# Light experts of a mixture-of-experts layer: w2 one block later instead of two, and the gate copy and the rounding copy exchanged between ScalarE and VectorE

## The chip, the cores and the metric

One NeuronCore of one Trainium2 chip runs the whole kernel. The metric is the device time of one launch in microseconds; the time of a kernel is the median of its runs. Beside the runs there is one profiled execution, whose trace is read here.

## What is computed

An encoder of two layers over 256 tokens of width 1024, in float32. Each layer mixes tokens (latent attention, a spatial gating branch, attention to a memory) and then channels. The channel mixer of the first layer is dense; that of the second is a top-2-of-8 mixture of experts, and the change lies there alone:

```python
def swiglu(h, w1, w3, w2):
    return (jax.nn.silu(h @ w1) * (h @ w3)) @ w2

def moe_swiglu(h, w_router, w1, w3, w2):
    logits = (h @ w_router).astype(jnp.float32)
    top_v, top_i = lax.top_k(logits, TOP_K)          # TOP_K = 2
    wts = jax.nn.softmax(top_v, axis=-1)
    combine = jnp.sum(jax.nn.one_hot(top_i, N_EXPERTS, dtype=jnp.float32) * wts[..., None], axis=-2)
    out = jnp.zeros_like(h)
    for e in range(N_EXPERTS):                       # 8 experts
        out = out + combine[..., e:e + 1] * swiglu(h, w1[e], w3[e], w2[e])
    return out
```

Per expert w1 and w3 are 1024 x 3584 and w2 is 3584 x 1024.

## The kernel before

**Weights in two parts.** TensorE multiplies operands of the type `float32r`, a rounded float32. To keep precision every weight W is split: ScalarE writes `whi`, W rounded (an ACTIVATE Copy from float32 to `float32r`, L1736), and VectorE writes `wlo` = W - whi (L2366). An activation is split in the same way. A product is then hi·hi + lo·hi + hi·lo, three matmuls.

**Pieces.** The weights of the experts come in pieces of 1 MB (128 partitions x 2048 floats), two for each block of w1, w3 and w2. SyncE's queue loads them into seven staging buffers `raw` (`load_item` waits until the `wlo` of seven pieces before is written). `whi` and `wlo` have three slots each (`SPLIT`): piece n can be cast only when TensorE has finished the products of piece n - 3. The list `e_items` gives the order of the pieces. Every engine follows it: `e_hi(end)` on ScalarE casts, `e_lo(end)` on VectorE splits all pieces up to `end`. `e_room(phase, kind, n)` gives that end: all pieces whose slot is free before the product named (for instance `e1` of a block) is complete. So the order of the work is written out by hand, and each engine runs its own list in order. ScalarE and VectorE call these two functions at matching places between their other work.

**Phases and blocks.** The eight experts are run in eight phases, sorted by load at run time, with the roles `"HLHLHLHH"`. A heavy phase (H) takes 128 token slots. A light phase (L: 1, 3 and 5) takes 64, and puts the high part of its rows in slots 0 to 63 and the low part in slots 64 to 127 of one operand, so that hi·hi and lo·hi are one matmul: two matmuls where a heavy phase has three. The hidden width of 3584 is run in seven blocks (`NM`) of 512. TensorE's list for block b is `up` of w1 into bank 0 (`e1`), `hidden_T` of block b-1 into bank 2 (`eT`), `up` of w3 into bank 1 (`e3`), and a `down` with w2 into banks 4 and 5 (`ey`). At the change of phase, block 0's `up` of the next phase stands around `hidden_T` of the last block, and `down` of the last block behind them.

**A heavy block.** ScalarE writes silu(e1) to `silu_m` (`e_silu`), VectorE multiplies it with e3 into `g32_m` (`hidden`), TensorE transposes that (`hidden_T`), ScalarE rounds the result (`hidden_hi`), VectorE takes the rest (`hidden_lo`), and `down(b-1)` uses both parts.

**A light block.** Here the high and low halves must be added before the silu. ScalarE copies e1 to `silu_m` (`e_silu`, L1744) and e3 to `g32_m` (`copy_gate`, L1754). `hidden_T` multiplies both with a folding matrix (L1212, 16 short matmuls into `eT`). ScalarE takes the silu of the first half of `eT` into `silu_t` (`silu_folded`, L1749). VectorE does the rest in `gated`: the multiply with the second half into `gated_t` (L2384), the rounding copy into the high slots of `gated_m` (L2387), and the subtract into the low slots (L2389). `down` waits for the semaphore `g_lo` of that subtract and, in a light phase, runs two blocks late: w2 of block b-2 in block b, none in block 1, and two blocks' worth at the end of the phase (`tail_items`).

**Order on the two engines in a light phase.** ScalarE in block b: casts up to `e_room(e1)`, up to `e_room(eT)`, `silu_folded(b-1)`, `e_silu(b)`, casts up to `e_room(e3)`, `copy_gate(b)`. VectorE: splits up to `e_room(e1)`, up to `e_room(e3)`, `gated(b-1)`. In block 6 the rows of the next phase are split too (`rows_hi_part` on ScalarE, `rows_lo` on VectorE, L2412). The result of a light phase is folded in block 1 of the next (`fold_result`, L1248, `store_result`).

Of the kernel before, what the change touches and what calls it, by code (L numbers as in the profile page):

```python
# [43 lines left out]
LIGHT = 64  # L44
# [202 lines left out]
def build(nc, x, mem, positions, g_mix, w_in, g_q, g_kv, w_uq, w_uk, w_uv, g_sg, w_s, b_s, g_mem,  # L247
# [31 lines left out]
    with ExitStack() as ctx:  # L279
# [284 lines left out]
            return w[0, :, b, half, :, :, :][e, :, :, :].rearrange("k p c -> p k c")  # L564


        def is_light(phase):
            return phase != "over" and light[phase]

        def halves(p, *blocks):  # L570
            return [(p, kind, b, half) for kind, b in blocks for half in range(2)]

# [1 line left out]
            return halves(p, ("w1", 0), ("w3", 0))  # L574

        def mid_items(p):
            lag = 2 if is_light(p) else 1
            return [i for b in range(1, NM)
                    for i in halves(p, ("w1", b), ("w3", b), *([("w2", b - lag)] if b >= lag else []))]

        def tail_items(p):
            return halves(p, *([("w2", NM - 2)] if is_light(p) else []), ("w2", NM - 1))

        e_items = head_items(0)
        for p in range(NE):
            e_items += mid_items(p) + (head_items(p + 1) if p < LAST else []) + tail_items(p)
        N_E = len(e_items)
        PER_E = N_E // NE
        HEAD = len(head_items(0))
# [117 lines left out]
        def _(pe):  # L707
# [461 lines left out]
            def e_part(tile, ready, n, j):  # L1169
# [2 lines left out]
                k = 2 if e_items[n][1] == "w2" else 4  # L1172
                return tile[:, (E0 + n) % SPLIT, :].rearrange("p (k c) -> p k c", k=k)

            def up(phase, kind, b_, j=0, rows=None):

                name = {"w1": "e1", "w3": "e3"}[kind]
                b = claim((phase, name, b_), j)
                for half in range(2):
                    n = nth_item[phase, kind, b_, half]  # L1180
                    w = e_part(whi, hi_ready, n, j)
                    if is_light(phase):
                        order = [(k, 0) for k in range(4)]
                    elif phase == 0 and b_ == 0:
                        order = [(k, a) for a in range(2) for k in range(4)]
                    else:
                        order = [(k, a) for k in range(4) for a in range(2)]
                    if rows is not None and phase != 0:
                        rows(half)
                    for k, a in order:  # L1190
                        if rows is not None and phase == 0 and k == 0:
                            rows(half) if a else pe.wait_ge(rows_hi, half + 1)
                        nc.tensor.matmul(b[:, :], hselT[a][:, half, tok(k)], w[:, k, :],  # L1193
                                         start=(half + k + a == 0), stop=False)
                    w = e_part(wlo, lo_ready, n, j)
                    for k in range(4):
                        ins = nc.tensor.matmul(b[:, :], hselT[0][:, half, tok(k)], w[:, k, :],  # L1197
                                               start=False, stop=(half == 1 and k == 3))
                    e_mark(ins, phase, n, *([(name, b_)] if half else []))
# [59 lines left out]
            def blocks(phase, j=0):  # L1259

                for b_ in range(1, NM):
                    up(phase, "w1", b_, j)
                    if b_ == 1 and phase != "over" and phase and light[phase - 1]:
                        fold_result(phase - 1)
                    hidden_T(phase, b_ - 1, j)
                    if phase != "over" and phase < LAST and b_ == NM - 1:

                        pe.wait_ge(slots_moved, 32 * phase + 16)
                        rows_T(phase + 1)
                    up(phase, "w3", b_, j)  # L1270
                    if phase == LAST and b_ == NM - 1:
                        down(phase, b_ - 1, j, (0,))
                        hidden_T(phase, b_, j)
                        down(phase, b_ - 1, j, (1,))
                    elif not is_light(phase):
                        down(phase, b_ - 1, j)
                    elif b_ > 1:
                        down(phase, b_ - 2)
                    if phase == LAST and b_ == 2:
                        select_T(phase, j)  # L1280

# [26 lines left out]
            for p in range(NE):  # L1308
                blocks(p)
                if p < LAST:  # L1310
                    up(p + 1, "w1", 0, 0, lambda half: read(pe, (p + 1, "rows", half)))
                    hidden_T(p, NM - 1)
                    up(p + 1, "w3", 0)
                    if light[p]:
                        down(p, NM - 2)
                    down(p, NM - 1)
            combine(LAST)
            marks["over"] = [count, 0]
# [168 lines left out]
        def _(act):  # L1487
# [239 lines left out]
            def e_hi(end, j=0):  # L1727
# [8 lines left out]
                    nc.scalar.activation(whi[:, (E0 + n) % SPLIT, :], raw[:, n % RAW, :], ACT.Copy).then_inc(hi_ready, 1)  # L1736
                n_done = max(n_done, end)

            def e_silu(phase, b_, j=0):

                b = full(act, (phase, "e1", b_), j)
                g = groups[phase, "e3", b_]
                act.wait_ge(bank_free[g.bank], g.use - 1 + g.per * j)
                free(nc.scalar.activation(silu_m, b[:, :], ACT.Copy if is_light(phase) else ACT.Silu), (phase, "e1", b_))  # L1744
# [3 lines left out]
                b = full(act, (p, "eT", b_))  # L1748
                nc.scalar.activation(silu_t, b[:, 0:BM * LIGHT], ACT.Silu).then_inc(silu_t_ready, 1)  # L1749

            def copy_gate(p, b_):

                b = full(act, (p, "e3", b_))
                free(nc.scalar.activation(g32_m, b[:, :], ACT.Copy), (p, "e3", b_))  # L1754

            def hidden_hi(phase, b_, j=0):

                b = full(act, (phase, "eT", b_), j)
                nc.scalar.activation(gated_m[0][:, b_ % 2, :], b[:, :], ACT.Copy).then_inc(g_hi, 1)

# [24 lines left out]
            def blocks(phase, j=0):  # L1785

                for b_ in range(1, NM):
                    e_hi(e_room(phase, "e1", b_), j)
                    if is_light(phase):
                        e_hi(e_room(phase, "eT", b_ - 1))  # L1790
                        silu_folded(phase, b_ - 1)
                    e_silu(phase, b_, j)
                    if b_ == 1 and phase != "over" and phase and light[phase - 1]:
# [5 lines left out]
                            reached(act, (phase, "rows", 1))  # L1799
                        act.dma_start(row_in_slot, rows_by_slot[phase + 1]).then_inc(slots_moved, 16)  # L1800
                    e_hi(e_room(phase, "eT", b_ - 1), j)
                    if is_light(phase):
                        e_hi(e_room(phase, "e3", b_))
                        copy_gate(phase, b_)
                    else:
                        hidden_hi(phase, b_ - 1, j)
                    if phase == LAST and b_ == 3:
                        select_T(phase, j)

# [20 lines left out]
            for p in range(NE - 1):  # L1830
# [7 lines left out]
                    e_hi(e_room(p, "eT", NM - 1))  # L1838
                    silu_folded(p, NM - 1)
                e_silu(p + 1, 0)  # L1840
                if not light[p]:
                    e_hi(e_room(p, "eT", NM - 1))
                    hidden_hi(p, NM - 1)
                if light[p + 1]:
                    e_hi(e_room(p + 1, "e3", 0))
                    copy_gate(p + 1, 0)
                e_hi(e_room(p, "ey", 0))

                act.wait_ge(slots_moved, 32 * p + 16)
# [30 lines left out]
        def _(dve):  # L1880
# [479 lines left out]
            def e_lo(end, j=0):  # L2360
# [6 lines left out]
                                    ALU.subtract).then_inc(lo_ready, 1)  # L2367
                n_done = max(n_done, end)

            def hidden(phase, b_, j=0):  # L2370

                if is_light(phase):
                    return
                b = full(dve, (phase, "e3", b_), j)
                read(dve, (phase, "e1", b_), j)
                free(V.tensor_tensor(g32_m, silu_m, b[:, :], ALU.mult), (phase, "e3", b_))

            def gated(p, b_):

                b = full(dve, (p, "eT", b_))  # L2380
                dve.wait_ge(silu_t_ready, light_block(p, b_))
                if light_block(p, b_) > 1:
                    dve.wait_ge(g_lo, light_block(p, b_) - 1)
                free(V.tensor_tensor(gated_t, silu_t, b[:, BM * LIGHT:2 * BM * LIGHT], ALU.mult), (p, "eT", b_))  # L2384
                read(dve, (p, "eT", b_))
                part, by_chunk = by_slot(gated_m[0][:, b_ % 2, :]), gated_t.rearrange("p (c s) -> p c s", c=BM)
                V.tensor_copy(part[:, :, 0:LIGHT], by_chunk).then_inc(g_hi, 1)  # L2387
                dve.wait_ge(g_hi, NM * p + b_ + 1)
                V.tensor_tensor(part[:, :, LIGHT:2 * LIGHT], by_chunk, part[:, :, 0:LIGHT].bitcast(F32),  # L2389
                                ALU.subtract).then_inc(g_lo, 1)  # L2390

            def hidden_lo(phase, b_, j=0):

# [1 line left out]
                last = phase in (LAST, "over") and b_ == NM - 1  # L2395
                e_lo(min(e_room(phase, "eT", b_), end - 1 if last else end), j)
                b = full(dve, (phase, "eT", b_), j)
                dve.wait_ge(g_hi, NM * (NE if phase == "over" else phase) + b_ + 1 + NM * j)
                part = [v[:, b_ % 2, :] for v in gated_m]
                free(V.tensor_tensor(part[1], b[:, :], part[0].bitcast(F32), ALU.subtract), (phase, "eT", b_))  # L2400

# [33 lines left out]
            def blocks(phase, j=0):  # L2435

                for b_ in range(1, NM):
                    e_lo(e_room(phase, "e1", b_), j)
                    if not is_light(phase):
                        hidden_lo(phase, b_ - 1, j)  # L2440
                    e_lo(e_room(phase, "e3", b_), j)
                    if phase != "over" and phase < LAST and b_ == NM - 1:
                        rows_lo(phase + 1)
                    if is_light(phase):
                        gated(phase, b_ - 1)
                    hidden(phase, b_, j)
                    if phase == LAST and b_ == 1:
                        last_choice()
# [24 lines left out]
            for p in range(NE - 1):  # L2473
                blocks(p)
                e_lo(e_room(p + 1, "e1", 0))
                if not light[p]:
                    hidden_lo(p, NM - 1)
                e_lo(e_room(p + 1, "e3", 0))
                if light[p]:
                    gated(p, NM - 1)  # L2480
                hidden(p + 1, 0)
            dve.wait_ge(flag_ready, 1)
            overflow = dve.value_load(more[0:1, 0:1], min_val=0, max_val=1)
# [68 lines left out]
```

## Time and profile before

| | |
|---|---|
| median of 3 runs | 1636.37 us (1635.29 to 1636.66) |
| profiled execution | 1635.29 us, its span in the trace 1633.5 us |
| granted TensorE clock, mean over the span | 0.996 |
| light phases | 1, 3 and 5 of 8, seven blocks each |
| heavy block, `e_silu` to `e_silu` | 16.81 us |
| light block, the same | 14.75 us |

The busy time of TensorE counts matmuls that overlap in its pipeline, and it is not TensorE at its peak. What a change in one stage is worth is read from that stage: which wait ends last there. The kernel is cut here into stretches that begin with the `e_silu` copy or silu of a block (L1744), since it follows the completion of `e1` closely. Phase 1's block 0 has it at 817.11 us, block 1 at 835.38, block 2 at 843.99, and so on; phase 2's block 0 at 921.03 and block 1 at 941.59.

### The profile page before, as it was taken

To read this page: it belongs to the slowest core of one execution; us is meant where nothing else is said; L and a number is where in the kernel's file an instruction comes from. 1 tells how busy PE (TensorE), PEld (TensorE's weight loads), DVE (VectorE), ACT (ScalarE), POOL (GpSimd) and SP (SyncE) were. 2 spreads that over 40 slices of the span, in tenths; PEclk is the share of its full clock that TensorE was granted. 3 is DMA by queue.
4 is the path that set the end of the run, shared out by engine and by line. 5 is a ranking of instruction groups with operands and counts; after the bars stand their busy time and mean duration, and the time that the engine had idled before them with its cause. 6 is when DMAs were issued, how large, how long until landed. Compare 5 with 4: busy or idle time off the path is not lost.

```text
span 1633.5 us, 21020 instructions
## 1 busy us (share of the span) xinstructions
PE 1583.0 (97%) x8224; PEld 1332.4 (82%) x8224; DVE 1279.7 (78%) x1204; ACT 1059.2 (65%) x988; POOL 31.4 (2%) x69
## 2 busy tenths in 40 slices
PE   9999999999999999999999999999999998999996
PEld 8988889999989888778877778777788777888885
DVE  7576667555576756698899989899888999888997
ACT  6654446343365444467788777888777887777774
POOL 1000000000000000020000000000000000000100
PEclk9999999999999999999999999999999999999998
DMA  7753488877355445669999999999999999999992
GB/s 237 225 186 134 142 267 277 301 231 240 116 183 171 161 136 181 258 249 410 401 403 409 408 410 389 372 411 408 409 375 390 394 409 409 408 392 358 400 405 116
DMA packets 186120, 497.48 MB, mean 305 GB/s; under 512 B 8534, under 2 KB 64400, under 8 KB 186016
## 3 DMA queue, kind: packets, MB, share of 16 engines
q1 hardware_dynamic: 180016, 479.23, 78.9%
q0 software_dynamic: 2624, 8.45, 1.5%
q10 hardware_dynamic: 3376, 8.39, 1.3%
q8 instruction: 68, 1.11, 0.3%
q14 instruction: 36, 0.29, 0.0%
HBM read 476.64 MB, written 19.40 MB: 304 GB/s over the span
## 4 chain that ended last, share of the span: by engine, by line
PE 73%; DVE 15%; ACT 6%; issue 5%; DMA 1%; ACTq 0%; POOL 0%; DVEq 0%; SPq 0%; POOLq 0%
PE bank L739 21%; PE bank L1193 14%; PE bank L1236 12%; PE bank L910 9%; DVE wlo L2366 9%; PE bank L1197 9%; ACT whi L1736 3%; PE bank L1212 2%; ACT whi L1503 1%; PE bank L729 1%; DVE wlo L1922 1%; PE bank L1024 1%; PE bank L1216 1%; DMA hn<-in_mem 1%; DVE cT L2384 1%
## 5 line engine op out<-in xcount | busy, mean ns | idle before, releaser
L2366 DVE TENSOR_TENSOR wlo<-raw,whi 128x2048 fp32r<-128x2048 f32 x328 | 740.8, 2287 | 82.6 <-ACT whi L1736 82.5
L1736 ACT ACTIVATE whi<-raw 128x2048 fp32r<-128x2048 f32 x328 | 625.6, 1916 | 168.9 <-PE bank L1197 90.4
L1922 DVE TENSOR_TENSOR wlo<-raw,whi 128x2048 fp32r<-128x2048 f32 (+3 forms) x121 | 259.2, 2148 | 175.0 <-ACT whi L1503 174.1
L1193 PE MATMUL bank<-whi,yT_hi 128*128 128x512 f32 x896 | 312.2, 396 | 0.0
L1503 ACT ACTIVATE whi<-raw 128x2048 fp32r<-128x2048 f32 (+3 forms) x121 | 217.7, 1801 | 141.4 <-PE bank L739 101.3
L1197 PE MATMUL bank<-wlo,yT_hi 128*128 128x512 f32 x896 | 245.1, 395 | 8.6 <-DVE wlo L2366 4.5
L1193 PE MATMUL bank<-whi,yT_lo 128*128 128x512 f32 x560 | 216.6, 390 | 0.0
L1197 PEld LDWEIGHTS bank<-wlo,yT_hi 128*128 128x128 f32 x896 | 165.0, 188 | 57.3 <-DVE wlo L2366 21.0
L1236 PE MATMUL bank<-whi,yT_hi 128*128 128x512 f32 x448 | 179.4, 400 | 22.6 <-DVE wlo L2366 16.6
L1193 PEld LDWEIGHTS bank<-whi,yT_hi 128*128 128x128 f32 x896 | 166.7, 188 | 33.4
L1236 PE MATMUL bank<-wlo,yT_hi 128*128 128x512 f32 x448 | 175.8, 392 | 0.0
L739 PE MATMUL bank<-hT_hi,whi 128*128 128x256 f32 x464 | 131.5, 283 | 0.0
L739 PE MATMUL bank<-hT_hi,wlo 128*128 128x256 f32 x464 | 131.4, 283 | 0.0
L739 PE MATMUL bank<-hT_lo,whi 128*128 128x256 f32 x464 | 131.4, 283 | 0.0
L1236 PEld LDWEIGHTS bank<-whi,yT_hi 128*128 128x128 f32 x448 | 84.6, 189 | 56.0 <-issue 22.8
L1193 PEld LDWEIGHTS bank<-whi,yT_lo 128*128 128x128 f32 x560 | 105.3, 188 | 21.1 <-DVE yT_lo L2305 0.2
L1236 PE MATMUL bank<-whi,yT_lo 128*128 128x512 f32 x280 | 109.1, 390 | 0.0
L1236 PEld LDWEIGHTS bank<-wlo,yT_hi 128*128 128x128 f32 x448 | 84.8, 189 | 16.8
L739 PEld LDWEIGHTS bank<-hT_hi,whi 128*128 128x128 f32 x464 | 89.1, 192 | 0.4
L739 PEld LDWEIGHTS bank<-hT_lo,whi 128*128 128x128 f32 x464 | 89.1, 192 | 0.4
L739 PEld LDWEIGHTS bank<-hT_hi,wlo 128*128 128x128 f32 x464 | 89.1, 192 | 0.0
L739 PE MATMUL bank<-whi,mT_hi 128*128 128x512 f32 (+1 forms) x204 | 79.6, 390 | 0.0
(323 smaller groups left out, 2061.2 us busy)
## 6 DMA issues: line engine op xcount, KB each, us to landing
raw<-in_moe_w SPq DMA_DIRECT2D x336, 1024.0 KB, 8.9
raw<-in_w_in SPq DMA_DIRECT2D x36, 1024.0 KB, 5.2
raw<-in_dense_w SPq DMA_DIRECT2D x30, 1024.0 KB, 6.5
raw<-in_w_br SPq DMA_DIRECT2D x12, 1024.0 KB, 5.0
rows_by_slot<-qxT SPq DMA_DIRECT2D x23, 512.0 KB, 7.1
raw<-in_w_out SPq DMA_DIRECT2D x8, 1024.0 KB, 5.1
raw<-in_w_mkv SPq DMA_DIRECT2D x6, 1024.0 KB, 8.4
cqkv<-rows_by_slot ACTq DMA_DIRECT2D x7, 512.0 KB, 6.8
```

What stands on the lines that cost most here:

```text
L729: ins = nc.tensor.matmul(bank, lhs(k), rhs(k), start=(k == 0), stop=(k == n - 1))
L739: ins = nc.tensor.matmul(bank, lhs(a, k), rhs(b, k), start=(start and k == chunks[0] and a + b == 0), stop=(stop and k == chunks[-1] and a ...
L910: ins = nc.tensor.matmul(bank, src(a, x0), w[b_][:, w0, :], start=(start and q + i == 0), stop=(stop and last))
L1024: ins = nc.tensor.matmul(b[:, t * SEQ:(t + 1) * SEQ], qT[0:QK, h, tok(t)], kT[0:QK, h, :], start=True, stop=True)
L1193: nc.tensor.matmul(b[:, :], hselT[a][:, half, tok(k)], w[:, k, :], start=(half + k + a == 0), stop=False)
L1197: ins = nc.tensor.matmul(b[:, :], hselT[0][:, half, tok(k)], w[:, k, :], start=False, stop=(half == 1 and k == 3))
L1212: ins = nc.tensor.matmul(b[:, a:a + LIGHT], src[:, tok(c)], fold[:, 0:LIGHT], start=True, stop=True)
L1236: ins = nc.tensor.matmul(banks[4 + n][:, :], gated_m[a][:, b_ % 2, tok(2 * half + c)], w[p][:, c, n * HALF:(n + 1) * HALF], start=(b_ + ha ...
L1503: nc.scalar.activation(whi[:, m % SPLIT, 0:floats(n)], raw[:, pieces[n][1], 0:floats(n)], ACT.Copy).then_inc(hi_ready, 1)
L1736: nc.scalar.activation(whi[:, (E0 + n) % SPLIT, :], raw[:, n % RAW, :], ACT.Copy).then_inc(hi_ready, 1)
L1922: V.tensor_tensor(wlo[:, m % SPLIT, 0:size], raw[:, pieces[n][1], 0:size], whi[:, m % SPLIT, 0:size].bitcast(F32), ALU.subtract).then_inc( ...
L2366: V.tensor_tensor(wlo[:, s, :], raw[:, n % RAW, :], whi[:, s, :].bitcast(F32), ALU.subtract).then_inc(lo_ready, 1)
```

## The change

In light phases `down` takes block b-1, as in heavy phases, and the list of pieces has one form for all phases. The copy of e3 to `g32_m` is done by VectorE (in `hidden`) instead of ScalarE (`copy_gate`). The rounding copy into the high slots is done by ScalarE (in `hidden_hi`) instead of VectorE. VectorE's multiply and subtract stand in `hidden_lo`, with a wait for ScalarE's copy between them; ScalarE's copy waits for the multiply. The casts up to `e_room(e3)` on ScalarE are no longer called before the end of a block.

```diff
@@ pieces
-        def mid_items(p):
-            lag = 2 if is_light(p) else 1
-            return [i for b in range(1, NM)
-                    for i in halves(p, ("w1", b), ("w3", b), *([("w2", b - lag)] if b >= lag else []))]
-        def tail_items(p):
-            return halves(p, *([("w2", NM - 2)] if is_light(p) else []), ("w2", NM - 1))
+            return [i for b in range(1, NM) for i in halves(p, ("w1", b), ("w3", b), ("w2", b - 1))]
...
@@ TensorE, blocks
-                    elif not is_light(phase):
+                    else:
                         down(phase, b_ - 1, j)
-                    elif b_ > 1:
-                        down(phase, b_ - 2)
...
-                    if light[p]:
-                        down(p, NM - 2)
                     down(p, NM - 1)
@@ ScalarE
-            def copy_gate(p, b_):
-                b = full(act, (p, "e3", b_))
-                free(nc.scalar.activation(g32_m, b[:, :], ACT.Copy), (p, "e3", b_))
             def hidden_hi(phase, b_, j=0):
+                if is_light(phase):
+                    read(act, (phase, "eT", b_))
+                    nc.scalar.activation(by_slot(gated_m[0][:, b_ % 2, :])[:, :, 0:LIGHT],
+                                         gated_t.rearrange("p (c s) -> p c s", c=BM), ACT.Copy).then_inc(g_hi, 1)
+                    return
...
                     e_hi(e_room(phase, "eT", b_ - 1), j)
-                    if is_light(phase):
-                        e_hi(e_room(phase, "e3", b_))
-                        copy_gate(phase, b_)
-                    else:
-                        hidden_hi(phase, b_ - 1, j)
+                    hidden_hi(phase, b_ - 1, j)
...
-                if not light[p]:
-                    e_hi(e_room(p, "eT", NM - 1))
-                    hidden_hi(p, NM - 1)
-                if light[p + 1]:
-                    e_hi(e_room(p + 1, "e3", 0))
-                    copy_gate(p + 1, 0)
+                e_hi(e_room(p, "eT", NM - 1))
+                hidden_hi(p, NM - 1)
                 e_hi(e_room(p, "ey", 0))
@@ VectorE
             def hidden(phase, b_, j=0):
+                b = full(dve, (phase, "e3", b_), j)
                 if is_light(phase):
+                    free(V.tensor_copy(g32_m, b[:, :]), (phase, "e3", b_))
                     return
...
             def hidden_lo(phase, b_, j=0):
...
+                if is_light(phase):
+                    dve.wait_ge(silu_t_ready, light_block(phase, b_))
+                    free(V.tensor_tensor(gated_t, silu_t, b[:, BM * LIGHT:2 * BM * LIGHT], ALU.mult), (phase, "eT", b_))
+                    dve.wait_ge(g_hi, count)
+                    part = by_slot(gated_m[0][:, b_ % 2, :])
+                    V.tensor_tensor(part[:, :, LIGHT:2 * LIGHT], gated_t.rearrange("p (c s) -> p c s", c=BM),
+                                    part[:, :, 0:LIGHT].bitcast(F32), ALU.subtract).then_inc(g_lo, 1)
+                    return
...
                     e_lo(e_room(phase, "e1", b_), j)
-                    if not is_light(phase):
-                        hidden_lo(phase, b_ - 1, j)
+                    hidden_lo(phase, b_ - 1, j)
                     e_lo(e_room(phase, "e3", b_), j)
                     if phase != "over" and phase < LAST and b_ == NM - 1:
                         rows_lo(phase + 1)
-                    if is_light(phase):
-                        gated(phase, b_ - 1)
                     hidden(phase, b_, j)
```

`hidden_lo` begins, for every phase, with the splits up to `e_room(eT)`. `gated` goes. At the change of phase VectorE runs `hidden_lo(p, 6)` ahead of the splits up to `e_room(e3)` for light phases too.

## Rows read from the trace of the kernel before

**Rows 1.** The page, busy time and share of each engine.
```profile
PE 1583.0 (97%) x8224; PEld 1332.4 (82%) x8224; DVE 1279.7 (78%) x1204; ACT 1059.2 (65%) x988; POOL 31.4 (2%) x69
```
**Rows 2.** Busy time by stretch: length, PE, PEld, DVE, ACT, POOL, clock, DMA share, GB/s.
```profile
835.38:843.99 8.61, 8.51 (x45) 6.79 (x44) 8.54 (x8) 8.60 (x8) 0.00 (x0) 1.00 1.03 414
874.19:888.94 14.75, 13.84 (x66) 10.50 (x65) 14.34 (x10) 12.52 (x11) 0.00 (x0) 1.00 1.03 409
888.94:904.11 15.17, 14.28 (x72) 11.00 (x71) 14.78 (x10) 12.51 (x11) 0.00 (x0) 1.00 1.03 409
904.11:921.03 16.92, 15.54 (x76) 12.46 (x75) 15.69 (x12) 13.36 (x13) 0.00 (x0) 1.00 1.03 409
921.03:941.59 20.56, 18.61 (x80) 14.50 (x79) 18.23 (x13) 14.76 (x12) 0.00 (x0) 1.00 1.03 409
...
960.58:977.39 16.81, 16.81 (x78) 13.91 (x77) 14.77 (x9) 12.49 (x8) 0.00 (x0) 1.00 1.03 409
```
**Rows 3.** Timeline of VectorE in a light block: start, length, instruction, count, idle before.
```profile
881.02 11.09 DVE L2366 TENSOR_TENSOR wlo<-raw,whi 128x2048 fp32r<-128x2048 f32 x5
...
892.44 2.29 DVE L2366 TENSOR_TENSOR wlo<-raw,whi 128x2048 fp32r<-128x2048 f32 x1 [0.33 <-ACT whi L1736]
...
894.65 0.41 DVE L2384 TENSOR_TENSOR cT<-cT,bank 128x256 f32<-128x256 f32 x1
...
895.10 0.29 DVE L2387 CAST yT_hi<-cT 128x256 fp32r<-128x256 f32 x1
...
895.42 0.43 DVE L2389 TENSOR_TENSOR yT_hi<-cT,yT_hi 128x256 fp32r<-128x256 f32 x1
...
895.77 11.09 DVE L2366 TENSOR_TENSOR wlo<-raw,whi 128x2048 fp32r<-128x2048 f32 x5
```
**Rows 4.** Timeline of TensorE and ScalarE around the fold of the same block.
```profile
886.60 1.89 PE L1212 MATMUL bank<-cT,sgv 128*128 128x64 f32 x16
...
888.67 0.36 ACT L1749 ACTIVATE cT<-bank 128x256 f32<-128x256 f32 x1
888.94 0.59 ACT L1744 ACTIVATE sgv<-bank 128x512 f32<-128x512 f32 x1
```
**Rows 5.** Instructions of one line each: duration in ns, least, median, most.
```profile
L2180 DVE COPY raw<-bank x8: 675/677/678, 136.1 to 565.7; 96x512 f32<-96x512 f32 x8
...
L1754 ACT ACTIVATE sgv<-bank x21: 572/577/597, 821.7 to 1362.2; 128x512 f32<-128x512 f32 x21
...
L2387 DVE CAST yT_hi<-cT x21: 293/294/297, 840.9 to 1382.4; 128x256 fp32r<-128x256 f32 x21
...
L1617 ACT ACTIVATE cT<-cT x24: 629/632/633, 113.1 to 655.3; 128x512 f32<-128x512 f32 x24
```
**Rows 6.** Timeline, a result of VectorE for which ScalarE waits, in the mixer.
```profile
591.02 0.68 DVE L2105 TENSOR_TENSOR cT<-bank,cqkv 128x512 f32<-128x512 f32 x1
...
591.74 0.63 ACT L1617 ACTIVATE cT<-cT 128x512 f32<-128x512 f32 x1 [2.96 <-DVE cT L2105]
```
**Rows 7.** Timeline of VectorE at the start of light phase 1.
```profile
827.86 2.29 DVE L2366 TENSOR_TENSOR wlo<-raw,whi 128x2048 fp32r<-128x2048 f32 x1 [0.74 <-ACT whi L1736]
831.65 8.90 DVE L2366 TENSOR_TENSOR wlo<-raw,whi 128x2048 fp32r<-128x2048 f32 x4 [1.49 <-ACT whi L1736]
```
**Rows 8.** Timeline of VectorE and TensorE at the end of light phase 1.
```profile
910.23 1.28 DVE L2412 TENSOR_TENSOR yT_lo<-bank,yT_hi 128x512 fp32r<-128x512 f32 x2
...
935.94 0.40 PE L1193 MATMUL bank<-whi,yT_hi 128*128 128x512 f32 x1
...
941.39 1.88 PE L1248 MATMUL bank<-mv,cT 128*128 128x512 f32 x4
```
**Rows 9.** The three light phases, block 1 to block 1 of the next, columns as above.
```profile
835.38:941.59 106.21, 98.56 (x459) 76.17 (x458) 101.31 (x67) 86.91 (x66) 0.00 (x0) 1.00 1.03 410
1061.97:1169.32 107.35, 99.72 (x459) 77.32 (x458) 101.63 (x67) 87.27 (x65) 0.00 (x0) 0.98 1.03 409
1289.70:1395.82 106.12, 98.41 (x459) 76.16 (x458) 101.28 (x67) 87.03 (x65) 0.00 (x0) 1.00 1.03 409
```

More of the change, by code:

```diff
@@ L564, in e_source @@
             return w[0, :, b, half, :, :, :][e, :, :, :].rearrange("k p c -> p k c")
-        def is_light(phase):
-            return phase != "over" and light[phase]
         def halves(p, *blocks):
@@ L576, in mid_items @@
         def mid_items(p):
-            lag = 2 if is_light(p) else 1
-            return [i for b in range(1, NM)
-                    for i in halves(p, ("w1", b), ("w3", b), *([("w2", b - lag)] if b >= lag else []))]
-        def tail_items(p):
-            return halves(p, *([("w2", NM - 2)] if is_light(p) else []), ("w2", NM - 1))
+            return [i for b in range(1, NM) for i in halves(p, ("w1", b), ("w3", b), ("w2", b - 1))]
         e_items = head_items(0)
         for p in range(NE):
-            e_items += mid_items(p) + (head_items(p + 1) if p < LAST else []) + tail_items(p)
+            e_items += mid_items(p) + (head_items(p + 1) if p < LAST else []) + halves(p, ("w2", NM - 1))
         N_E = len(e_items)
@@ L1173, in e_part, with is_light @@
                 return tile[:, (E0 + n) % SPLIT, :].rearrange("p (k c) -> p k c", k=k)
+            def is_light(phase):
+                return phase != "over" and light[phase]
             def up(phase, kind, b_, j=0, rows=None):
@@ L1737, in e_hi, with is_light @@
                 n_done = max(n_done, end)
+            def is_light(phase):
+                return phase != "over" and light[phase]
             def e_silu(phase, b_, j=0):
@@ L1789, in blocks @@
                     if is_light(phase):
-                        e_hi(e_room(phase, "eT", b_ - 1))
+                        e_hi(e_room(phase, "eT", b_ - 1), j)
                         silu_folded(phase, b_ - 1)
@@ L2368, in e_lo, with is_light @@
                 n_done = max(n_done, end)
+            def is_light(phase):
+                return phase != "over" and light[phase]
             def hidden(phase, b_, j=0):
+                b = full(dve, (phase, "e3", b_), j)
                 if is_light(phase):
+                    free(V.tensor_copy(g32_m, b[:, :]), (phase, "e3", b_))
                     return
-                b = full(dve, (phase, "e3", b_), j)
                 read(dve, (phase, "e1", b_), j)
                 free(V.tensor_tensor(g32_m, silu_m, b[:, :], ALU.mult), (phase, "e3", b_))
[L2378 to L2390, printed above, removed]
             def hidden_lo(phase, b_, j=0):
@@ L2397, in hidden_lo @@
                 b = full(dve, (phase, "eT", b_), j)
-                dve.wait_ge(g_hi, NM * (NE if phase == "over" else phase) + b_ + 1 + NM * j)
+                count = NM * (NE if phase == "over" else phase) + b_ + 1 + NM * j
+                if is_light(phase):
[6 more added lines that the diff above has]
+                    return
+                dve.wait_ge(g_hi, count)
                 part = [v[:, b_ % 2, :] for v in gated_m]
@@ L2475, in _ @@
                 e_lo(e_room(p + 1, "e1", 0))
-                if not light[p]:
-                    hidden_lo(p, NM - 1)
+                hidden_lo(p, NM - 1)
                 e_lo(e_room(p + 1, "e3", 0))
-                if light[p]:
-                    gated(p, NM - 1)
                 hidden(p + 1, 0)
```

## The prediction, made before the changed kernel was run

> **What bounds the kernel now.** I read the totals first [rows 1]: TensorE looks full at 97%, but that is a busy time of pipelined matmuls over the whole run, and the change touches only phases 1, 3 and 5, the three light ones of the eight expert phases. So I cut the first light phase into stretches at the start of each block's `e_silu` copy [rows 2]. In the block from 874.19 to 888.94 us VectorE is busy 14.34 us of 14.75, TensorE's busy time (13.84) is lower, ScalarE has 12.52, and the DMA engines are full at 409 GB/s. A block takes six pieces of 1,048,576 bytes, which at 409 GB/s is 2.56 us each, 15.38 us for six: the block of 14.75 us is faster than its supply and lives on the seven staging buffers. From 888.94 on that reserve is used up, and the blocks stretch to 15.17. A heavy block takes 16.81 us with TensorE busy throughout.
>
> Next the timeline of VectorE in one light block [rows 3]. Its sum closes: five splits from 881.02 at 2.20 us from start to start (the group of five is 11.09 long, less 2.29, over 4), then 0.33 idle until a cast of ScalarE, a sixth split at 892.44, the three small instructions of `gated` from 894.65, the next split at 895.77. That is 8.80 + 2.62 + 2.21 + 1.12 = 14.75 us. So VectorE sets the pace, it runs almost without a gap, and whatever makes it wait is paid in full. Note why it hardly waits: the multiply needs only a result of ScalarE that came at 888.67 [rows 4], six microseconds before, and everything from the multiply to the two parts of the hidden rows is done on VectorE itself.
>
> **The change, part by part.** I call the six pieces of a block w1a, w1b, w3a, w3b, w2a, w2b.
>
> (1) The w2 block is used one block after its up products instead of two, and the double w2 work at the end of a phase goes. Matmuls, pieces and bytes stay the same in number; between `e1` of block 1 and `e1` of block 1 of the next phase there are 42 pieces before and after. Before, they are spread 4, 6, 6, 6, 6, 6, 8 over seven intervals (8.61 us for the first and 20.56 for the last [rows 2]); after, 6 in each. No gain by itself. What it costs: `down(b-1)` now stands on TensorE directly behind `up` of w3 in the block in which the hidden rows are made, so `gated`'s chain is no longer a block early.
>
> (2) The copy of the gate moves from ScalarE to VectorE. ScalarE takes 0.577 us [rows 5]. VectorE from PSUM is not shown for 128x512; the nearest row is its copy of 96x512 from PSUM, 0.677 us. Bounds: 0.43 us (the removed cast's rate of 0.294 for 256, it reads SBUF) and 0.69. I take 0.68, of which 0.60 is spacing to the next instruction.
>
> (3) The rounding copy of the hidden rows moves from VectorE (0.294, spacing 0.33) to ScalarE. The nearest rows are 0.36 us for 256 elements from PSUM [rows 4] and, for 512, 0.632 from SBUF against 0.577 from PSUM [rows 5], so 0.40; bounds 0.36 and 0.45. So VectorE has 0.60 - 0.33 = 0.27 us more work per block, ScalarE 0.18 less.
>
> (4) The piece that costs is the order. VectorE now does: multiply, *wait for ScalarE's copy*, subtract, then the split of w2b. ScalarE does: casts up to w2a, `silu_folded`, `e_silu`, *wait for VectorE's multiply*, copy, and only then the cast of w2b. The slot of w2b's cast comes free only with the products of w3a, which come after `eT`; the call that casts it stood ahead of `copy_gate` (the room of `e3`), and that call is gone: it is cast by the next block's first call, behind `hidden_hi`. The two engines hand over twice in a row: ScalarE stands idle until the multiply, and what is queued behind its copy is the cast that VectorE needs next. Laid out with the multiply at 0: it ends at 0.41; ScalarE starts 0.04 later (as from 591.70 to 591.74 in [rows 6]), copies from 0.45 to 0.85; VectorE subtracts 0.89 to 1.32; the cast of w2b starts 0.10 before the copy's end (888.67 + 0.36 against 888.94 in [rows 4]) and takes 1.92, 0.75 to 2.67; VectorE splits w2b from 2.71, so it was idle 0.48 + 1.39 us. Then the gate copy at 4.91, and the five splits w1a to w2a at 5.51, 7.71, 9.91, 12.11, 14.31, and the next multiply at 16.51. **The light block takes 16.51 us** instead of 14.75 to 15.2.
>
> Does anything else set that cycle? TensorE: eight matmuls of w2a from 1.37 (24 matmuls take 5.45 us in [rows 8], so eight 1.82 and four 0.91; the fold 1.9 [rows 4]), w2b when it is split at 5.00, to 6.9; w1a waits for its split at 7.80, w1b for 10.0; fold 11.0 to 12.8; w3 to 16.5; the next `down` at 17.83. It waits 1.3 us there and never delays the others. ScalarE's casts need products three pieces back: w3a at 7.15, w3b at 9.05, w2a at 11.2, each done 0.8 to 1.2 us before VectorE comes to it, and its two silu instructions end at 13.9. The supply needs 6 pieces in 16.51, 381 GB/s, under the 409 shown, so the loads stop mattering.
>
> (5) A light phase in full. The first multiply: VectorE's four splits from 831.65 [rows 7] were w3a, w3b, w1a, w1b of the next block; now the third is w2a, and the multiply stands behind it at 831.65 + 6.60 = 838.25, which is 2.87 us after `e1` of block 1. The gate copy of block 0 falls into the 0.74 us that VectorE idles ahead of 827.86 [rows 7]. Then five cycles of 16.51 = 82.55, one more with the lower part of the next phase's rows (1.28 us for two, [rows 8], of which 1.20 to the next start) = 17.71; the last multiply is at 938.51. From there TensorE decides, since the next phase is heavy: its w3 products of block 0 end some 2.3 us after that multiply (w1a from its split at 9.03 of the cycle to 10.0, w1b to 12.8, fold, w3 to 20.0 of the 17.71), the split of w2b is ready at 5.00, w2b ends at 6.9, w1 of block 1 takes 5.45, as from 935.94 to 941.39 [rows 8], and `e1` comes at 12.6. From `e1` of block 1 to `e1` of block 1 of the next phase: 2.87 + 100.26 + 12.6 = 115.7 us. Before it is 106.21, 107.35 and 106.12 [rows 9]. The differences are 9.5, 8.4 and 9.6, **27.5 us in all**. The interval behind it, with `store_result`, has the same pieces and order before and after and keeps its length.
>
> The profiled execution took 1635.29 us for its span of 1633.5; 1635.3 + 27.5 = 1662.8. The median of the runs is 1636.4, so 1.1 above; I say 1663.
>
> Bounds of the sum: the hand-over from ScalarE to VectorE and back could take 0.04 (shown) to 0.2 (what TensorE's results need: the fold ends at 888.49, ScalarE starts at 888.67, [rows 4]), over 18 cycles and two hand-overs up to +6; the copies at their bounds are -5 to +2; and up to 2 us that I may have missed at each phase's end, where all engines are near one another, +6.
>
> A rule of the Trainium skill bears on parts (2) to (4). The rows show VectorE at 14.34 of 14.75 us and ScalarE at 12.52 [rows 2], and the cast at 0.294 against some 0.40 [rows 5]. The Trainium skill (Perfetto Trace Analysis, Optimizing Scalar/DVE Operations) says that where VectorE is saturated, moving some work to ScalarE may pay; by it the moved cast alone would take 21 x 0.33 = 7 us off, while the gate copy against it puts 12.6 on. The same advice speaks against the copy from PSUM: the Trainium skill (Advanced Engine Details and Errata, The Read-Write Bubble) puts ScalarE nearer to PSUM and VectorE nearer to SBUF, and both moves go the other way. The rows agree (0.577 against 0.677, 0.294 against 0.40), and by busy time alone the sum would be +5.7 us, not 27.5.
>
> **The rivals.**
> A: busy time decides, the waits hide. If w2b's cast ran ahead of the copy, VectorE would lose only the 0.48 us: six splits 13.20, gate copy 0.60, multiply to subtract 1.32, 15.12, and the supply's 15.38 us would hold. 1.13 us less in six cycles of three phases: 1663 - 20 = 1643. Against it: ScalarE's queue is in order, and the call that casts w2b is behind the copy.
> B, the other side: the end of a phase gets lighter. Before, VectorE idles 16.92 - 15.69 and 20.56 - 18.23 us in the two stretches of the crowded tail [rows 2]; evened out, that is 3.6 us per phase, against 0.27 x 7 = 1.9 of more work: -1.7 per phase, 1630 us. It decides if the double hand-over costs under 1.7 / 7 = 0.24 us a block; the way through ScalarE alone is 0.48.
> C: the hand-over is longer, because TensorE's late `down` pushes on casts (w3a needs w2b's products, its slack is 0.8 us, the smallest). With 0.5 us more on each of 18 cycles, and the loss at the phase's end: 1675.
> D: the waiting is absorbed by the loads. Where the supply had been the limit all along, slower blocks would cost nothing: 1636. For it: 409 GB/s in every stretch. Against it: a block at 14.75, under the supply's 15.38, and the heavy block at 16.81, full of TensorE's work [rows 2].
>
> **How the numbers follow.** A change of this kernel is told from none at about 0.2%, 3.3 us. Chances: my sum 0.78, A 0.08, C 0.07, D 0.04, B 0.03. Slower by over 0.2%: 0.78 + 0.08 + 0.07 = 0.93; same 0.04; faster 0.03. The range takes in the bounds of the sum (1657 to 1674) and stretches downward towards A for a part of the idle that hides: 1652 to 1675.
>
> **What would show it.** The light block in steady state at 16.5 us; VectorE idle for some 1.4 us before one split per block, released by ScalarE's cast, and 0.5 us ahead of the subtract; ScalarE idle for about 2.5 us ahead of its new copy of 128x256, released by VectorE's multiply; the gate copy on VectorE near 0.68 us; TensorE's wait ahead of w2 released by VectorE's subtract; no waits on loads in the light phases; heavy blocks still at 16.81. Wrong if the blocks come out at 15.4 (A), if VectorE's idle before the casts shrinks in total (B), or if ScalarE's casts wait for TensorE more than now (C).

## The result and the profile after

The changed kernel takes 1665.44 us (median of 4 runs, 1664.66 to 1666.19) against 1636.51 before: ratio 1.0178, 95% interval 1.0161 to 1.0196. The forecast was 1663, in a range of 1652 to 1675, with 0.93 on slower. In its profiled execution the span is 1663.1 us against 1633.5.

The three light phases first, as in [rows 9]: stretches from `e1` of block 1 to `e1` of block 1 of the next phase, then one light block in steady state (columns as there).

```profile
837.05:952.92 115.87, 98.96 (x459) 77.06 (x458) 102.83 (x66) 86.06 (x66) 0.00 (x0) 0.99 1.00 386
1073.33:1189.21 115.88, 97.65 (x459) 76.16 (x458) 102.84 (x66) 85.98 (x66) 0.00 (x0) 1.00 1.01 385
1309.55:1425.44 115.89, 97.68 (x459) 76.21 (x458) 102.84 (x66) 85.89 (x67) 0.00 (x0) 1.00 1.00 387
869.86:886.38 16.52, 13.59 (x66) 10.51 (x65) 14.66 (x10) 12.25 (x11) 0.00 (x0) 1.00 1.00 382
```

Each phase takes 115.9 us. The differences from before are 9.66, 8.53 and 9.77, together 27.96 us of the 29.6 by which the spans differ. The other 1.7 us lie ahead of the light phases: `e1` of phase 1's block 0 comes at 818.78 instead of 817.11, where the change has moved nothing yet; in the profiled executions of the kernels below the same point lies between 817.07 and 820.39. In the first of the three VectorE's busy time grew by 1.5 us (101.31 to 102.83) while the phase grew by 9.7, so VectorE waits. TensorE's busy time hardly moved, and the transfers fell from 410 to 386 GB/s.

VectorE's timeline in a light block, which answers to [rows 3]. L2352 is the split, L2377 the multiply, L2380 the subtract, L2363 the gate copy.

```profile
882.87 6.69 DVE L2352 TENSOR_TENSOR wlo<-raw,whi 128x2048 fp32r<-128x2048 f32 x3
889.47 0.41 DVE L2377 TENSOR_TENSOR cT<-cT,bank 128x256 f32<-128x256 f32 x1
890.37 0.42 DVE L2380 TENSOR_TENSOR yT_hi<-cT,yT_hi 128x256 fp32r<-128x256 f32 x1 [0.48 <-ACT yT_hi L1749]
892.17 2.29 DVE L2352 TENSOR_TENSOR wlo<-raw,whi 128x2048 fp32r<-128x2048 f32 x1 [1.38 <-ACT whi L1727]
894.38 0.68 DVE L2363 COPY sgv<-bank 128x512 f32<-128x512 f32 x1
894.98 11.09 DVE L2352 TENSOR_TENSOR wlo<-raw,whi 128x2048 fp32r<-128x2048 f32 x5
905.99 0.41 DVE L2377 TENSOR_TENSOR cT<-cT,bank 128x256 f32<-128x256 f32 x1
```

From multiply to multiply 16.52 us. Two idle times per block are new: 0.48 us until ScalarE's rounding copy, 1.38 us until ScalarE's cast of the second w2 piece. ScalarE's timeline of the same place shows why they come in a pair. L1749 is the rounding copy, L1727 the cast.

```profile
886.38 0.59 ACT L1738 ACTIVATE sgv<-bank 128x512 f32<-128x512 f32 x1
889.92 0.42 ACT L1749 ACTIVATE yT_hi<-cT 128x256 fp32r<-128x256 f32 x1 [2.95 <-DVE cT L2377]
890.24 5.50 ACT L1727 ACTIVATE whi<-raw 128x2048 fp32r<-128x2048 f32 x3
```

ScalarE stands 2.95 us idle for VectorE's multiply with the cast behind it in its list. Then it copies, casts, and now VectorE stands idle for that cast, which could have been done in the 2.95 us. TensorE waits ahead of each of the two w2 pieces, 1.19 us for the subtract and 1.66 us for the second piece's split. Its granted clock in a block like this is 1.00 (last line of the first rows); block 1 of the first light phase alone has 0.90, behind a wait of 2.02 us (see the last section):

```profile
890.85 0.50 PE L1231 MATMUL bank<-whi,yT_hi 128*128 128x512 f32 x1 [1.19 <-DVE yT_hi L2380]
...
894.61 0.47 PE L1231 MATMUL bank<-whi,yT_hi 128*128 128x512 f32 x1 [1.66 <-DVE wlo L2352]
```

### The profile page after: what moved, and what is told of

The parts are those of the page before. It is cut to its first block, busy times and chain, and to the rows that moved or that the text cites. A ratio compares the mean times of both kernels' runs of the same rounds, so it can differ in the third digit from the quotient of the medians.

```text
span 1663.1 us, 21020 instructions
## 1 busy us (share of the span) xinstructions
PE 1582.4 (95%) x8224; PEld 1332.9 (80%) x8224; DVE 1286.1 (77%) x1204; ACT 1054.5 (63%) x988; POOL 32.4 (2%) x69
## 4 chain that ended last, share of the span: by engine, by line
PE 65%; DVE 22%; ACT 6%; issue 4%; DMA 1%; SPq 0%; ACTq 0%; POOL 0%; DVEq 0%; POOLq 0%
PE bank L731 20%; DVE wlo L2352 16%; PE bank L1188 12%; PE bank L1231 12%; PE bank L902 9%; PE bank L1192 6%; ACT whi L1727 3%; ACT whi L1494 1%; PE bank L721 1%; DVE wlo L1908 1%; PE bank L1016 1%; PE bank L1211 1%; DMA x_sb<-in_x 1%; DVE sgv L2363 1%; DMA hn<-in_mem 1%
## 5 line engine op out<-in xcount | busy, mean ns | idle before, releaser
L2352 DVE TENSOR_TENSOR wlo<-raw,whi 128x2048 fp32r<-128x2048 f32 x328 | 740.8, 2286 | 96.7 <-ACT whi L1727 96.0
L1727 ACT ACTIVATE whi<-raw 128x2048 fp32r<-128x2048 f32 x328 | 621.6, 1914 | 141.4 <-PE bank L1231 69.3
```

Source lines behind the costliest of these rows:

```text
L2352: V.tensor_tensor(wlo[:, s, :], raw[:, n % RAW, :], whi[:, s, :].bitcast(F32), ALU.subtract).then_inc(lo_ready, 1)
```

## The experiments

Each was timed against the kernel before on the same chip. The theory (H): the double hand-over costs, above all the cast that stands behind a waiting copy. Rivals: VectorE's added work (W), w2 one block late (L). The line numbers shift a little from version to version; the names of the operands tell which instruction it is.

**1. The cast ahead of the wait.** One call added in the changed kernel, and the same at the change of phase:

```diff
                     e_hi(e_room(phase, "eT", b_ - 1), j)
+                    if is_light(phase):
+                        e_hi(e_room(phase, "e3", b_), j)
                     hidden_hi(phase, b_ - 1, j)
```

> The changed kernel with one call moved: in light phases ScalarE casts the second w2 piece ahead of its wait for VectorE's multiply, not behind its copy. Theory H (the double hand-over): VectorE keeps its 0.5 us wait between multiply and subtract but no longer waits 1.38 us for the cast, and TensorE gets that piece 1.5 us earlier; VectorE's own cycle is then 15.04 us, under the supply's 15.38, so a light block takes 15.1 to 15.4 us and a light phase 106 to 108 us from e1 of block 1 to e1 of block 1 of the next, against 115.9: 1636 to 1642 us, ratio 1.000 to 1.004. Rival W (VectorE's added work and the 0.5 us wait are what costs): only part comes back, 1655 us or more. Rival L (w2 one block later is what costs, through the three weight slots): the light block stays above 16 us.

Measured 1640.55 us, ratio 1.0021 (1.0011 to 1.0030). VectorE's timeline:

```profile
868.59 0.41 DVE L2381 TENSOR_TENSOR cT<-cT,bank 128x256 f32<-128x256 f32 x1
869.48 0.43 DVE L2384 TENSOR_TENSOR yT_hi<-cT,yT_hi 128x256 fp32r<-128x256 f32 x1 [0.48 <-ACT yT_hi L1749]
869.82 2.28 DVE L2356 TENSOR_TENSOR wlo<-raw,whi 128x2048 fp32r<-128x2048 f32 x1
```

And one block by stretch:

```profile
865.49:880.54 15.05, 13.59 (x66) 10.52 (x65) 14.57 (x10) 12.48 (x10) 0.00 (x0) 1.00 1.03 410
```

The 0.48 us is still there, the 1.38 us is gone, and a light block takes 15.05 us (15.04 forecast). Phase 1 takes 107.47 us instead of 115.87. So 25 of the 29 us hang on the place of one cast in ScalarE's list.

**2. The rounding copy back on VectorE.**

In VectorE's `hidden_lo`:

```diff
                     free(V.tensor_tensor(gated_t, silu_t, b[:, BM * LIGHT:2 * BM * LIGHT], ALU.mult), (phase, "eT", b_))
+                    V.tensor_copy(part[:, :, 0:LIGHT], gated_t.rearrange("p (c s) -> p c s", c=BM)).then_inc(g_hi, 1)
                     dve.wait_ge(g_hi, count)
```

ScalarE's copy in `hidden_hi` goes, and VectorE waits ahead of the two copies as it did in `gated` (not shown).

> The changed kernel with the rounding copy of the hidden rows given back to VectorE (multiply, rounding copy, subtract in a row there); the gate copy stays on VectorE and w2 stays one block late. Theory H: no hand-over is left in the chain, VectorE's cycle is six splits 13.2, gate copy 0.6, the three small ones 1.12: 14.92 us, under the supply's 15.38; light blocks of 15.0 to 15.4, 1636 to 1641 us. VectorE has here more busy time than in any other version (0.6 us more per light block than before the change), so rival W says it is no faster than the changed kernel: 1665 us. Rival L: 1655 us or more.

Measured 1635.07 us, ratio 0.9985 (0.9975 to 0.9994); the light block takes 14.93 us, and the kernel is 0.9 us under what was expected.

```profile
865.45:880.39 14.94, 13.60 (x66) 10.49 (x65) 14.87 (x11) 12.09 (x10) 0.00 (x0) 1.00 1.03 410
```

VectorE's busy time here is 14.87 of 14.94 us in a block, more than in any other version, and the kernel is faster than the changed one by 30 us. Rival W falls with this, and rival L too, since w2 is still one block late here.

**3. The gate copy back on ScalarE**, behind its rounding copy:

```diff
                     hidden_hi(phase, b_ - 1, j)
+                    if is_light(phase):
+                        e_hi(e_room(phase, "e3", b_), j)
+                        copy_gate(phase, b_)
```

The same stands at the change of phase, and VectorE's copy in `hidden` goes.

> The changed kernel with the gate copy given back to ScalarE, behind its rounding copy; the hand-over stays. Theory H: only the 0.60 us of the gate copy leave VectorE's cycle, and the cast of w1's first piece may come 0.1 us late for it: light block 15.9 to 16.0 us instead of 16.52, some 11 us back over 21 blocks: 1653 to 1656 us. Rival W (VectorE's busy time decides): with VectorE's work now below that before the change, 1640 us or less. Rival L: nothing or little comes back, since the blocks wait for w2: 1660 us or more.

Measured 1655.16 us, ratio 1.0110 (1.0093 to 1.0127), steady blocks of about 16.0 us (15.99 from multiply to multiply). VectorE's two idle times are unchanged, and the cycle lost 0.52 us, most of the copy's 0.60:

```profile
887.56 0.43 DVE L2390 TENSOR_TENSOR yT_hi<-cT,yT_hi 128x256 fp32r<-128x256 f32 x1 [0.48 <-ACT yT_hi L1754]
889.36 13.38 DVE L2363 TENSOR_TENSOR wlo<-raw,whi 128x2048 fp32r<-128x2048 f32 x6 [1.38 <-ACT whi L1727]
```

**4. Only the lag**, in the kernel before:

```diff
-            lag = 2 if is_light(p) else 1
+            lag = 1
...
-                    elif not is_light(phase):
+                    else:
                         down(phase, b_ - 1, j)
-                    elif b_ > 1:
-                        down(phase, b_ - 2)
```

The end of the phase loses its second w2 block in the same way, as in the changed kernel.

> The kernel before with the order of the pieces alone changed: w2 one block late in light phases, all copies where they were, the multiply still behind the splits of both w2 pieces. By the prediction's own part (1) it costs nothing by itself: 1636 to 1640 us. Worked out again for this order it does cost: TensorE can begin w2 only 1.15 us after the multiply starts, its first piece is done at 3.1, the cast of w1's second piece waits for that and VectorE, with the first piece of w1 split at 3.3, idles until 5.0; later the cast of the second w2 piece waits for w3: a light block of 15.4 to 16.1 us, 1643 to 1656 us.

Measured 1722.15 us, ratio 1.0515 (1.0497 to 1.0532): far outside both expectations. Two blocks by stretch, and TensorE's timeline in the first:

```profile
854.73:872.89 18.16, 14.47 (x66) 11.65 (x65) 14.21 (x10) 12.41 (x10) 0.00 (x0) 0.91 0.90 338
872.89:891.98 19.09, 15.40 (x66) 12.48 (x65) 14.77 (x10) 12.41 (x10) 0.00 (x0) 0.82 0.92 343
```

```profile
861.70 0.80 PE L1236 MATMUL bank<-whi,yT_hi 128*128 128x512 f32 x1 [3.69 <-DVE yT_hi L2385]
862.29 0.63 PE L1236 MATMUL bank<-wlo,yT_hi 128*128 128x512 f32 x1
862.72 0.63 PE L1236 MATMUL bank<-whi,yT_hi 128*128 128x512 f32 x1
...
864.73 0.40 PE L1236 MATMUL bank<-wlo,yT_hi 128*128 128x512 f32 x1
864.96 0.39 PE L1236 MATMUL bank<-whi,yT_hi 128*128 128x512 f32 x1
```

ScalarE and VectorE behind them:

```profile
865.22 7.51 ACT L1732 ACTIVATE whi<-raw 128x2048 fp32r<-128x2048 f32 x4 [4.74 <-PE bank L1236]
867.17 8.89 DVE L2362 TENSOR_TENSOR wlo<-raw,whi 128x2048 fp32r<-128x2048 f32 x4 [3.32 <-ACT whi L1732]
```

In this order VectorE multiplies behind the splits of *both* w2 pieces, and TensorE, which needs the result one block sooner, waits 3.69 us. Then the first matmuls of w2 follow one another at 0.43 us instead of 0.23: the granted clock is 0.91 and 0.82 in these stretches, which is part of the time at 1.2 GHz instead of 2.4, after that wait. w2's slots come free later, the next cast waits for them (4.74 us), VectorE waits 3.32 us for the cast, and VectorE sets the block.

**5. Only the copies**, with w2 two blocks late again in the changed kernel (the reverse of experiment 4's diff).

> The changed kernel with w2 two blocks late again in light phases (order of the pieces, TensorE's order and the double work at the end as before the change), but with the exchanged copies and the double hand-over as changed. Theory H: ScalarE's cast still stands behind its copy and VectorE's cycle is still 16.51 us, now between blocks 2 and 6; the first interval has four pieces and the last eight, so the phase is as long as in the changed kernel, some 115 to 117 us: 1661 to 1668 us. TensorE does not wait for VectorE's subtract any more. Theory L (w2 one block late is what costs in the changed kernel): 1645 us or less.

Measured 1675.86 us, ratio 1.0231 (1.0216 to 1.0247). With the lag undone the kernel is slower, not faster, which speaks against rival L once more. It is also 8 us above my range. VectorE keeps its 0.48 and 1.38 us and waits another 0.49 us (in other blocks up to 0.8) for a cast that itself waits 1.0 us for TensorE's products, the kind of delay that rival C named. TensorE no longer waits for the subtract and runs the first w2 piece at once, but it then waits for the second in one stretch of about 2.5 us, and after it the clock falls again:

```profile
1131.00 0.47 PE L1233 MATMUL bank<-whi,yT_hi 128*128 128x512 f32 x1 [2.49 <-DVE wlo L2358]
...
1132.54 0.63 PE L1233 MATMUL bank<-whi,yT_hi 128*128 128x512 f32 x1
1132.97 0.63 PE L1233 MATMUL bank<-wlo,yT_hi 128*128 128x512 f32 x1
```

```profile
1123.42:1140.51 17.09, 14.60 (x66) 11.88 (x65) 14.74 (x10) 12.24 (x10) 0.00 (x0) 0.90 1.00 380
```

**6. Both copies back**, experiments 2 and 3 together. What is left of the change is w2 one block late and the multiply between the splits of the two w2 pieces.

> The changed kernel with both copies given back (rounding copy on VectorE, gate copy on ScalarE); what is left of the change is w2 one block late and the place of the multiply: behind the split of the first w2 piece and ahead of the second. It differs from the kernel with the lag alone changed (1722 us) by that place alone. Theory: TensorE gets VectorE's parts one split, 2.2 us, earlier, and its wait ahead of w2 shrinks from 3.7 us to 1.5 or less, which leaves the granted clock high; VectorE's cycle is 14.32 us, the supply's 15.38 decides: blocks of 14.4 to 15.4, 1632 to 1638 us. If the lag as such did the harm in that kernel, it stays above 1690 us.

Measured 1629.07 us, ratio 0.9945 (0.9931 to 0.9958). It is 3 us under what was expected. Against experiment 4 this is 93 us for the place of three short instructions. Two blocks, and TensorE's waits in one of them:

```profile
853.57:867.86 14.29, 13.28 (x66) 10.65 (x65) 14.22 (x10) 12.43 (x11) 0.00 (x0) 1.00 1.03 408
867.86:882.21 14.35, 13.29 (x66) 10.65 (x65) 14.28 (x10) 12.43 (x10) 0.00 (x0) 1.00 1.03 410
```

```profile
857.68 0.50 PE L1231 MATMUL bank<-whi,yT_hi 128*128 128x512 f32 x1 [0.83 <-DVE yT_hi L2391]
...
859.98 0.47 PE L1231 MATMUL bank<-whi,yT_hi 128*128 128x512 f32 x1 [0.18 <-DVE wlo L2360]
```

VectorE is busy without a gap, 14.3 us a block, until the reserve of loads is used up. The later blocks of the first light phase take 15.2 to 15.4, the supply's pace; in the other two the fourth block takes 16.45 and 16.03. In the one of 16.45 ScalarE waits three times for loads, 0.65 to 0.92 us each, and TensorE's next wait ahead of w2 is 2.17 us, in a block with a granted clock of 0.89. It ran a second time beside experiment 9:

> The kernel with both copies back once more, beside the one with the moved store, since its gain over the kernel before is under one per cent: 1628 to 1632 us, ratio 0.993 to 0.997.

Measured 1628.67 us, ratio 0.9945 (0.9931 to 0.9958).

**7 to 9. The store behind the cast.** Block 1 after a light phase takes 19 us in every version. One call moved on ScalarE, in the kernel before and in those of experiments 2 and 6:

```diff
-                    if b_ == 1 and phase != "over" and phase and light[phase - 1]:
-                        store_result(phase - 1)
...
                     hidden_hi(phase, b_ - 1, j)
+                    if b_ == 1 and phase != "over" and phase and light[phase - 1]:
+                        store_result(phase - 1)
```

> The kernel before with one call moved: the store of a light phase's folded result on ScalarE, in block 1 of the next phase, goes behind the block's cast and rounding copy. In every version block 1 after a light phase takes 18.95 to 19.0 us against 16.81, and VectorE idles 3.0 to 3.2 us for a cast that stands behind two copies and the issue of a store, each waiting. It is the same kind of fault: an instruction that waits stands in front of a cast. If so, that block shrinks to 17 us or a little more, three times: 1630 to 1632 us. If the fold on TensorE itself is what takes the time (two of 0.59 us and waits), 1635 us.

Measured 1635.58 us, ratio 0.9986 (0.9977 to 0.9995). The larger gain that was expected did not come: VectorE's idle time of 3.16 us went to 0.78 and 1.60, but the block only from 18.99 to 18.53. TensorE is the bound there, busy 18.86 us of the 18.99 before and all of the 18.53 after, and what lengthens its block is the fold itself, 1.7 us from its start to the next matmuls:

```profile
941.23 1.88 PE L1248 MATMUL bank<-mv,cT 128*128 128x512 f32 x4
942.94 0.60 PE L1216 MATMUL bank<-ident,sgv 128*128 128x128 f32 x4
```

> The kernel with the rounding copy back on VectorE (1635.1 us), with the same call moved as well. The two gains lie in different stretches and should add: 1629 to 1631 us, ratio 0.995 to 0.997.

Measured 1631.78 us, ratio 0.9962 (0.9949 to 0.9976), 0.8 us above the times that were expected and within the ratios.

> The kernel with both copies back (1629.1 us), with the store of the folded result moved behind the cast and rounding copy as well. The move took 0.43 us off each of the three blocks after a light phase in the two kernels that had it (18.96 to 18.53 us): 1.3 us less, 1627 to 1629 us, too little to be told from no move by the times; the blocks' lengths in the trace will tell: 18.5 us.

Measured 1628.84 us, ratio 0.9951 (0.9938 to 0.9965), with 18.53 us in that block, and in its times not to be told from the kernel of experiment 6.

## Why the prediction held, point by point

| step | forecast | measured |
|---|---|---|
| VectorE waits for the rounding copy | 0.48 us | 0.48 |
| VectorE waits for the cast behind it | 1.39 us | 1.38 |
| light block | 16.51 us | 16.52 |
| gate copy on VectorE | 0.68 us | 0.68 |
| rounding copy on ScalarE | 0.40 us | 0.42 |
| `e1` of block 1 to the first multiply | 2.87 us | 2.87 |
| last multiply to `e1` of the next block 1 | 12.6 us | 12.7 |
| a light phase | 115.7 us | 115.9 |
| three phases against before | +27.5 us | +27.96 |

**Part (4), the order,** carried the sum, and experiment 1 shows it: with the cast ahead of the wait the kernel is 0.2% above the one before. By busy time alone the forecast would have been +5.7 us; experiment 2, with the most work on VectorE, is no slower than the kernel before. The Trainium skill (Perfetto Trace Analysis, Optimizing Scalar/DVE Operations) says that work moved off a saturated VectorE may pay. Here the rounding copy was moved so and cost 30 us (experiment 2 against the changed kernel), since its result is waited for on the spot and a cast stood behind it; with the cast ahead it costs 5 (experiment 2 against experiment 1). The copy itself took 0.42 us there instead of 0.29.

**Part (1), the lag,** failed as a statement about the lag: it put the place of the multiply among the splits at nothing. I gave it "no gain by itself" and saw only a chain that is no longer a block early. The lag alone costs 85 us where the multiply stands behind both splits (experiment 4), and with the multiply between them and no hand-over it gains 8 (experiment 6). What saved the sum is that the layout in part (4) had the multiply at its new place. Why experiment 6 beats the kernel before was not tried by itself; the rows point to its even spread, 14.3 us a block, where that one had ScalarE's cast 0.33 us late in each and VectorE idle in the crowded tail. The idle time that rival B named was then in part there to be had, but the hand-over took more than it gave.

**Rival A** was the nearest. I priced it at 1643, by the supply's 15.38 us in every block; measured as an experiment it is 1640.6, since the reserve in the staging buffers lets blocks of 15.05 pass for most of a phase. **C** was not seen in the changed kernel: ScalarE's casts came in time, apart from the one behind the copy. That the clock would fall from one longer wait of TensorE was in none of my cases. The changed kernel has that wait in two halves, 1.19 and 1.66 us; experiment 5 has it in one of 2.49. **D** is excluded: 386 GB/s, no wait for loads in the light phases, and the blocks longer all the same.

**The bounds.** Two of them do not come out. The upper ones give 1663 + 6 + 2 + 6 = 1677 us, not 1674; and the lower bound of 0.43 us for the gate copy does not follow from 0.294 us for half as many elements, which in proportion gives 0.59. Neither was needed, at 1665.4 us and 0.68. ScalarE's wait ahead of its new copy was put at 2.5 us and is 2.95; nothing in the sum hung on it.

## What to carry to other kernels

In a list that an engine runs in order, put whatever is ready ahead of whatever waits: a copy of 0.4 us cost 25 us because a cast stood behind its wait. Before moving work to the less busy engine, ask whether its result is needed at once and what is queued behind it there; lay out one cycle with every wait. An idle gap, even of 3 us, is worth only what the engine that sets the block gets from it.

## What the runs showed that I had not expected

The order of three short instructions on VectorE can change TensorE's clock: experiments 4 and 6 differ in that alone. In the steady blocks of the changed kernel, waits of 1.19 and 1.66 us ahead of w2 left the granted clock at 1.00. Waits of 2.48 to 2.84 us in the blocks of experiment 5 went with 0.83 to 0.91, those of 3.69 us and more in the first light phase of experiment 4 with 0.82 to 0.91, and some of the matmuls behind them ran at 0.43 us a piece instead of 0.23.

In between, the length of the wait alone does not tell. The changed kernel has the same wait in block 1 of each light phase, 2.02, 2.01 and 2.01 us, and the clock fell behind the first only:

```profile
837.05:853.36 16.31, 13.89 (x61) 10.50 (x60) 14.45 (x10) 12.36 (x11) 0.00 (x0) 0.90 1.02 404
1073.33:1089.60 16.27, 12.52 (x61) 9.59 (x60) 14.41 (x10) 12.21 (x10) 0.00 (x0) 1.00 1.02 399
```

The block is no longer for it, since TensorE does not set it. The kernel before does the same in its crowded tail: 1.84 us at 931.81 with 1.00, 1.83 us at 1158.33 with 0.92, and there the stretch is 1.2 us longer (21.76 instead of 20.56).

How the 85 us of experiment 4 divide between the wait and the slower matmuls stays open, since no version holds the clock during the wait. An estimate from the rows: the first eight matmuls of w2 need 3.03 us from first start to last start there (861.70 to 864.73) and 1.72 us in the changed kernel (890.85 to 892.57), so some 1.3 us of the 3.4 by which that block (18.16) exceeds 14.75 go with the clock.
